# The first matrix of the experts loaded in runs of 16384 bytes by halves

## The chip, the cores and the metric

The kernel runs on one core of a Trainium2 chip. The metric is the device time of one execution in microseconds (us); lower is better. Single executions of this kernel lie within about 0.3% of each other.

## The reference

`reference` computes two transformer blocks on one sequence of 256 tokens with 1024 features, in float32. The first block has stick-breaking attention, an RWKV-7 time mix, gates and a feed-forward of width 2816. The second has a pooling mixer, a state-space mixer and, last, a mixture of 32 experts in 4 groups of 8, of which each token takes two. The part that this change touches is the mixture:

```
def expert_block(args):
    xb, e = args
    hu = xb @ w13[e]
    a_, b_ = jnp.split(hu, 2, axis=-1)
    return (jax.nn.silu(a_) * b_) @ w2[e]
```

`w13` is 1024 x 1024 for each expert (4 MB), `w2` is 512 x 1024 (2 MB). The weights of all 32 experts are read, 201 MB. The tokens' results are weighted, added to the residual, and a root-mean-square norm ends the computation.

## The kernel before

All engines run one program each, written out by hand, tied by semaphores. SyncE (SP) issues the loads of weights; TensorE (PE) multiplies; ScalarE and VectorE move results out of the banks.

The expert stage goes through 16 pairs of experts, p = 0 to 15, x = 0 and 1 within a pair. Each expert has room for 64 tokens; the two experts of a pair stand in the lower and the upper half of a bank. For one pair PE does `hidden(p)` (L1402 to 1415): for each k of 8 rows of the first matrix (a row is 128 input features; partition p holds features 8p to 8p + 7, so its eight rows lie in one run of 32768 bytes in memory), for two halves of the output and for x of 2, one matmul of 64 columns of tokens by 512 outputs. That is 8 matmuls for a row and 64 for a pair (L1413). Then come `combine` of the pair before (L1450), `turn_ac` (L1420), `turn_weights` (L1426) and `expert_out` (L1437, 32 matmuls with the second matrix). At odd p, `gather` (L1393) also fetches the tokens of the next two pairs.

The first matrix has one buffer for each x: the first in `ring`, the second in `arena`. So the next pair's matrix may be loaded only where this pair has been multiplied. `hidden` waits for the two rows of a quarter on semaphore `w13_full[c]`, c = 0 to 3, and gives each quarter back with `w13_used`. On SP, `next_w13(p)` (L657 to 662) waits for each of the four gifts in turn and issues two loads of 1 MB (L631), each of 128 partitions with a run of 8192 bytes. The second matrix has two sets of buffers, so `next_w2` (L664 to 668, loads at L637) is two pairs ahead: four loads of 1 MB a pair. All loads go through SP's one queue, in the order in which SP issues them. For p below 4 (`LEADING`), `next_w2(p)` follows `next_w13(p)`; from there on the second matrix's loads come one pair later, so that SP never waits long for them.

Pair 0 is loaded ahead, while the router is still at work: x = 1 first, with the second matrices of pairs 0 and 1, and x = 0 when the ring is free (L643 to 654).

ScalarE's `silu(p)` (L1936) waits until the whole first matrix has been used. A second form of the stage, for inputs where an expert has more than 64 tokens (PE's `Else` branch, L1494 to 1525), isn't run with these inputs.

Of the kernel before, what the change touches and what calls it, by code (L numbers as in the profile page):

```python
# [29 lines left out]
P = 128  # L30
SEQ = 256
NT = SEQ // P
D = 1024
KD = D // P
# [23 lines left out]
EF = 512  # L58
KE = EF // P
# [2 lines left out]
SLOT = 4096  # L62
CAP = 64
RING = 3
LEVELS = 6
NPAR = 3

# [243 lines left out]
def build(nc, A, out):  # L311
    BANK = plan_banks()
    ctx = ExitStack()
    with ctx:
        sems = {}

        def S(name):
            if name not in sems:
                sems[name] = ctx.enter_context(nc.semaphore(name))
            return sems[name]  # L320

        start = {}
# [13 lines left out]
        hT = sb("hT", [P, KD, SEQ])  # L336
# [220 lines left out]
        WHOLE_NORM = {0: 1, 1: 2, 2: 3, 6: 4}  # L557
        EP = EXPERTS // 2
        LEADING = 4
        w13_full = [S(f"w13_full{c}") for c in range(KD // 2)]  # L560
        w2_full = [[S(f"w2_full{q}{c}") for c in range(KE // 2)] for q in range(2)]
        base = ring[:, :, :].rearrange("p r w -> p (r w)")
        w13s = [[x.rearrange("p (k c) -> p k c", k=4) for x in two]
# [14 lines left out]
        def _(sp):  # L578
# [47 lines left out]
                    sp.dma_start(dst, src).then_inc(slot_full[r], 16)  # L626
                freed_by[r] = last

            def load_w13(p, c, x):
                e = p * 2 + x  # L630
                sp.dma_start(w13s[x][c // 2][:, 2 * (c % 2):2 * (c % 2) + 2, :],  # L631
                             w13_d[:, bass.ds(e, 1), 2 * c:2 * c + 2, :].rearrange("p e k c -> p (e k) c")
                             ).then_inc(w13_full[c], 16)

            def load_w2(p, q, c, x):
                e = p * 2 + x
# [7 lines left out]
            for x in (1, 0):  # L644
                if x == 0:
                    for c in range(KE // 2):
                        for y in range(2):
                            load_w2(1, 1, c, y)
                    for r in range(RING):
                        filled(sp, freed_by[r])  # L650
                for c in range(KD // 2):
                    load_w13(0, c, x)
                for c in range(KE // 2):
                    load_w2(0, 0, c, x)

            def next_w13(p):
                for c in range(KD // 2):
                    sp.wait_ge(S("w13_used"), p * 4 + (c + 1))  # L660
                    for x in range(2):
                        load_w13(p + 1, c, x)

            def next_w2(p, q, used):  # L664
                for c in range(KE // 2):
                    sp.wait_ge(S("w2_used"), used + (c + 1))
                    for x in range(2):
                        load_w2(p + 2, q, c, x)

            with sp.Fori(0, LEADING // 2) as it:  # L670
                for q in range(2):
                    next_w13(it * 2 + q)
                    next_w2(it * 2 + q, q, it * 4 + 2 * q)

            next_w13(LEADING)
            with sp.Fori(0, EP // 2 - 1 - LEADING // 2) as it:
                for q in range(2):
                    next_w13(it * 2 + (LEADING + 1 + q))
                    next_w2(it * 2 + (LEADING + q), q, it * 4 + 2 * (LEADING + q))
            for i in range(NT):  # L680
                for n in range(2):
                    if (i, n) != (1, 1):
                        sp.wait_ge(S("y_out"), 2 * i + n + 1)
                        sp.dma_start(out_tok[:, i, n * 512:(n + 1) * 512], xres[:, i, n * 512:(n + 1) * 512]).then_inc(S("stored"), 16)
# [4 lines left out]
        def _(pe):  # L689
# [708 lines left out]
            def both(b, x):  # L1398

                return bank[b][x * CAP:(x + 1) * CAP, 0:512]  # L1400

            def hidden(p, q, quads):  # L1402

                pe.wait_ge(S("hg"), quads * 4)
                if not isinstance(p, int) or p > 0:
                    pe.wait_ge(S("ac_turned"), p)
                    pe.wait_ge(S("w_turned"), p)
                for c in range(KD // 2):
                    pe.wait_ge(w13_full[c], p * 32 + 32)
                    for k in (2 * c, 2 * c + 1):  # L1410
                        for half in range(2):
                            for x in range(2):
                                last = mm(both(6 + half, x), hg[:, k, (2 * q + x) * CAP:(2 * q + x + 1) * CAP],  # L1413
                                          w13s[x][k // 4][:, k % 4, half * EF:(half + 1) * EF], start=(k == 0), stop=(k == KD - 1))
                    last.then_inc(S("w13_used"), 1)

            def turn_ac(p):
                pe.wait_ge(S("ac"), p + 1)
# [75 lines left out]
            with pe.Else():  # L1494

                clear_sums()
                with pe.Fori(0, EP // 2) as two:
                    for q in range(2):
                        it = two * 2 + q
                        for c in range(KD // 2):  # L1500
                            pe.wait_ge(w13_full[c], it * 32 + 32)
                        for x in range(2):
                            for i in range(NT):
                                for half in range(2):
                                    for k in range(KD):
                                        last = mm(bank[4 + 2 * i + half][:, 0:512], hT[:, k, i * P:(i + 1) * P],
                                                  w13s[x][k // 4][:, k % 4, half * EF:(half + 1) * EF], start=(k == 0), stop=(k == KD - 1))
                                    last.then_inc(S("hidden"), 1)
                            for i in range(NT):
                                pe.wait_ge(S("act_out"), it * 4 + (2 * x + i + 1))  # L1510
                                for f in range(KE):
                                    last = nc.tensor.transpose(bank[4 + 2 * i][:, f * P:(f + 1) * P],
                                                               ac[:, i, f * P:(f + 1) * P], ident)
                                last.then_inc(S("turns"), 1)
                            for c in range(KE // 2):
                                pe.wait_ge(w2_full[q][c], two * 32 + 32)
                            for i in range(NT):
                                pe.wait_ge(S("turned"), it * 4 + (2 * x + i + 1))
                                for n in range(2):
                                    for f in range(KE):  # L1520
                                        last = mm(bank[2 * i + n][:, 0:512], acT[:, i, f, :],
                                                  w2s[q][x][f // 2][:, f % 2, n * 512:(n + 1) * 512],
                                                  start=False, stop=False, skip_group_check=True)
                                if x == 1:
                                    last.then_inc(*((S("w13_used"), 4) if i == 0 else (S("w2_used"), 2)))

        @block.scalar
        def _(act):
# [397 lines left out]
            with act.If(many < 1):  # L1926
                def gathered(t, half, b):

                    act.wait_ge(S("gathered"), t * 4 + (2 * half + 1))
                    for k2 in range(2):  # L1930
                        k = 4 * half + k2
                        ins = A_(hg[:, k, :], bank[b][:, k2 * SEQ:(k2 + 1) * SEQ], ACT.Identity, bias=modc[:, 24 + k:25 + k],
                                 scale=modc[:, 32 + k:33 + k])
                    ins.then_inc(S("hg"), 1)

                def silu(p):  # L1936
                    act.wait_ge(S("w13_used"), p * 4 + 4)
                    A_(sa[:, 0, :], bank[6][:, :], ACT.Silu).then_inc(S("sa"), 1)  # L1938

                def turned(p):  # L1940
                    act.wait_ge(S("turns"), p + 1)
                    A_(acT[:, 0, :, :], bank[6][:, :].rearrange("p (f t) -> p f t", f=KE), ACT.Copy).then_inc(S("ac_turned"), 1)  # L1942

                def slots_out(p):
                    for n in range(2):
                        act.wait_ge(S("y_slots"), p * 2 + (n + 1))
                        A_(y_hi[n], y_out[:, n, :], ACT.Copy).then_inc(S("y_high"), 1)  # L1947

                def pair(p):
                    silu(p)  # L1950
                    turned(p)
                    slots_out(p)

                gathered(0, 0, 4)
                gathered(0, 1, 6)
                pair(0)
                with act.Fori(0, EP // 2 - 1) as it:
                    p = it * 2 + 1
                    silu(p)
                    gathered(it + 1, 0, 4)  # L1960
                    turned(p)
                    gathered(it + 1, 1, 4)
                    slots_out(p)
                    pair(it * 2 + 2)
                pair(EP - 1)
# [835 lines left out]
```

## Time and profile before

| | us |
|---|---|
| median of 3 runs | 1193.23 |
| lowest and highest | 1190.25, 1193.51 |
| the profiled execution | 1192.08 |
| its span, first to last instruction | 1190.3 |
| PE busy (share of the span) | 1111.1 (93%) |
| PE weight load busy | 765.3 (64%) |
| VectorE busy | 475.6 (40%) |
| ScalarE busy | 350.9 (29%) |

The profile is of one execution; its times count from the first instruction. Busy PE isn't PE at its peak, since matmuls overlap and their ends are modelled. The page shows the span in 40 slices of 29.8 us; a digit is the busy share of a slice in tenths, 9 is 90% or more. The DMA share is the mean over the core's 16 DMA engines of the time that their packets took; it can exceed 1 a little, as packets overlap. A row of the windows gives, for each engine, busy us and in brackets the instructions; then the granted TensorE clock, the DMA share and GB/s.

### The profile page before, as it was taken

The numbers are of one execution on the slowest core, as the hardware profiler recorded it, in microseconds if no ns is written. First come the engines' busy times: TensorE is split into PE (matmuls) and PEld (weight loads), VectorE is DVE, ScalarE is ACT, GpSimd is POOL, SyncE is SP. The second block draws the span as 40 slices with busy tenths as digits, with TensorE's granted clock in tenths as the row PEclk, the third lists the DMA queues.
The fourth block names the chain that finished last, engine by engine and source line by source line (L and its number), as shares of the span: only waits on it lengthen the run. The fifth ranks groups of instructions, "written<-read, shape, count | busy, mean of one in ns | idle before, by whom it ended". The sixth has DMA issues, their size and how long they took to land.

```text
span 1190.3 us, 16137 instructions
## 1 busy us (share of the span) xinstructions
PE 1111.1 (93%) x6673; PEld 765.3 (64%) x6673; DVE 475.6 (40%) x704; ACT 350.9 (29%) x502; POOL 41.7 (4%) x34
## 2 busy tenths in 40 slices
PE   6999999999999999999999999999989989898986
PEld 5996878778997999987798554434333434242422
DVE  4744243544576343445765734122212212121212
ACT  5622222115455343335654231101111101010102
POOL 0002210000020101100000000000000000000000
PEclk9999999999999999999998999999999999999999
DMA  9444256241353656465446687999999999999995
GB/s 324 165 174 139 81 174 212 72 142 71 142 198 121 212 158 197 147 242 179 141 170 213 251 343 286 418 420 420 420 421 421 421 420 422 419 422 419 422 419 204
DMA packets 95054, 316.69 MB, mean 266 GB/s; under 512 B 7878, under 2 KB 32790, under 8 KB 70294
## 3 DMA queue, kind: packets, MB, share of 16 engines
q1 hardware_dynamic: 93958, 313.19, 68.4%
q10 hardware_dynamic: 1040, 2.69, 0.7%
q8 instruction: 43, 0.70, 0.2%
q14 instruction: 13, 0.11, 0.0%
HBM read 314.81 MB, written 1.05 MB: 265 GB/s over the span
## 4 chain that ended last, share of the span: by engine, by line
PE 72%; DMA 20%; DVE 5%; ACT 2%; issue 1%; SPq 0%; POOL 0%; DVEq 0%; ACTq 0%
DMA arena<-in_w 19%; PE bank L1413 11%; PE bank L749 10%; PE bank L750 10%; PE bank L751 10%; PE bank L980 5%; PE bank L1437 4%; PE bank L735 4%; PE bank L726 3%; PE bank L909 2%; PE bank L1393 1%; PE bank L936 1%; PE bank L1450 1%; PE bank L696 1%; DVE arena L2262 1%
## 5 line engine op out<-in xcount | busy, mean ns | idle before, releaser
L1413 PE MATMUL bank<-ring,hT 128*64 128x512 f32 x512 | 226.9, 595 | 29.7 <-DMA arena<-in_w 28.5
L1413 PE MATMUL bank<-arena,hT 128*64 128x512 f32 x512 | 226.9, 595 | 0.0
L1413 PEld LDWEIGHTS bank<-ring,hT 128*64 128x64 f32 x512 | 67.8, 137 | 182.1 <-issue 130.8
L751 PE MATMUL bank<-h_high,ring_low 128*128 128x256 f32 x624 | 176.1, 282 | 0.0
L547 DVE TENSOR_TENSOR ring_low<-ring,hi_high 128x2048 fp32r<-128x2048 f32 (+2 forms) x58 | 125.9, 2216 | 102.9 <-ACT hi_high L1584 102.9
L749 PE MATMUL bank<-h_high,hi_high 128*128 128x256 f32 x528 | 150.8, 286 | 0.7 <-DVE h_low L2088 0.7
L750 PE MATMUL bank<-h_low,hi_high 128*128 128x256 f32 x528 | 149.9, 284 | 0.0
L1584 ACT ACTIVATE hi_high<-ring 128x2048 fp32r<-128x2048 f32 (+2 forms) x58 | 104.5, 1855 | 92.8 <-DMA ring<-in_w_ffn_up 35.6
L1437 PE MATMUL bank<-arena 128*64 128x512 f32 x384 | 113.3, 595 | 7.1 <-DVE hT L2689 6.6
L751 PEld LDWEIGHTS bank<-h_high,ring_low 128*128 128x128 f32 x624 | 119.3, 191 | 0.0
L2695 DVE TENSOR_TENSOR arena<-arena,bank 128x512 f32<-128x512 f32 x16 | 17.3, 1083 | 230.8 <-ACT arena L1938 230.8
L749 PEld LDWEIGHTS bank<-h_high,hi_high 128*128 128x128 f32 x528 | 100.1, 190 | 1.8 <-issue 1.7
L750 PEld LDWEIGHTS bank<-h_low,hi_high 128*128 128x128 f32 x528 | 100.5, 190 | 0.1
L1938 ACT ACTIVATE arena<-bank 128x512 f32<-128x512 f32 x16 | 9.6, 599 | 232.6 <-PE bank L1413 232.6
L1413 PEld LDWEIGHTS bank<-arena,hT 128*64 128x64 f32 x512 | 67.8, 137 | 0.0
L980 PEld LDWEIGHTS bank<-arena 128*128 128x128 f32 x512 | 58.7, 192 | 8.8 <-issue 6.9
L980 PE MATMUL bank<-arena 128*128 128x128 f32 x512 | 61.8, 278 | 0.9 <-issue 0.9
L1437 PEld LDWEIGHTS bank<-arena 128*64 128x64 f32 x384 | 35.1, 137 | 40.5 <-issue 39.4
L1437 PE MATMUL bank<-ring,arena 128*64 128x512 f32 x128 | 56.6, 595 | 4.3 <-ACT arena L1942 4.3
L2709 DVE SCALAR_TENSOR_TENSOR con<-bank,small,arena 128x512 f32<-128x512 f32 x32 | 24.0, 751 | 86.3 <-PE bank L1437 86.3
L1947 ACT ACTIVATE y_high<-con 128x512 fp32r<-128x512 f32 x32 | 20.2, 630 | 125.1 <-DVE con L2709 125.1
L726 PE MATMUL bank<-hT,ring 128*128 128x256 f32 x224 | 48.8, 379 | 0.0
(408 smaller groups left out, 1747.3 us busy)
## 6 DMA issues: line engine op xcount, KB each, us to landing
arena<-in_w SPq DMA_DIRECT2D x112, 1024.0 KB, 23.0
ring<-in_w SPq DMA_DIRECT2D x80, 1024.0 KB, 20.5
ring<-in_w_in SPq DMA_DIRECT2D x15, 2048.0 KB, 7.8
ring<-in_w_ada SPq DMA_DIRECT2D x12, 2048.0 KB, 8.1
ring<-in_w_ffn_gate SPq DMA_DIRECT2D x11, 1024.0 KB, 5.4
ring<-in_w_ffn_up SPq DMA_DIRECT2D x11, 1024.0 KB, 8.0
ring<-in_w_ffn_down SPq DMA_DIRECT2D x5, 2048.0 KB, 7.9
ring<-in_w_o SPq DMA_DIRECT2D x2, 2048.0 KB, 8.4
```

Source lines behind the costliest of these rows:

```text
L547: return eng.tensor_tensor(ring_lo[:, r, c0:c1], ring[:, r, c0:c1], high_of(n)[:, c0:c1].bitcast(F32), ALU.subtract)
L726: last = mm(ps[:, j * SEQ:(j + 1) * SEQ], w[:, k, c:c + P], hT[:, k, :], start=(k == 0), stop=(k == KD - 1))
L735: last = mm(ps[:, 0:512], lhs[k][:, i * P:(i + 1) * P], w[:, k, 0:512], start=(k == 0), stop=(k == nk - 1))
L749: mm(ps, a[0], b[0], start=start, stop=False)
L750: mm(ps, a[0], b[1], start=False, stop=False)
L751: return mm(ps, a[1], b[0], start=False, stop=stop)
L909: last = mm(ps[32 * j:32 * j + 32, 0:512], cb[:, k, :], w[:, k, :], start=(kk == 0), stop=(kk == 1))
L980: last = mm(ps[:, j * P:(j + 1) * P], left(4 * q + j), right(4 * q + j), start=True, stop=True)
L1413: last = mm(both(6 + half, x), hg[:, k, (2 * q + x) * CAP:(2 * q + x + 1) * CAP], w13s[x][k // 4][:, k % 4, half * EF:(half + 1) * EF], st ...
L1437: last = mm(both(4 + n, x), acT[:, 0, f, x * CAP:(x + 1) * CAP], w2s[q][x][f // 2][:, f % 2, n * 512:(n + 1) * 512], start=(f == 0), stop= ...
L1584: A_(high_of(n)[:, f], ring[:, r, f], ACT.Copy).then_inc(S("high"), 1)
L2709: V.scalar_tensor_tensor(y_out[:, n, :], bank[4 + n][:, :], slot_gate[:, 0:1], g2[:, n * 512:(n + 1) * 512], ALU.mult, ALU.mult).then_inc( ...
```

## The change

The first matrix is loaded and waited for in halves of four rows (two semaphores instead of four): two loads of 2 MB for a half, with runs of 16384 bytes. PE still gives back by quarters, and SP waits for two gifts before each half. Two refills differ. The first one (pair 1) goes in steps of 1, 1, 2, 2 and 2 rows, and pair 0 gives its rows back in the same five steps. The last one (pair 15) goes by quarters of two rows. In both, PE still waits for four rows at once: `w13_count` is the count that each half's semaphore has reached when all its loads have landed. SP's loops of the first pairs and of the last ones are written out. PE's branch for crowded experts is reshaped with the same work.

```diff
+EARLY_ROWS = (0, 1, 2, 4, 6, KD)
+QUARTERS = (0, 2, 4, 6, KD)
+EARLY = len(EARLY_ROWS) - 1
...
-        w13_full = [S(f"w13_full{c}") for c in range(KD // 2)]
+        w13_full = [S(f"w13_full{c}") for c in range(2)]
+
+        def w13_count(p, c):
+
+            if isinstance(p, int) and p == 0:
+                return 32
+            last = 32 if isinstance(p, int) and p == EP - 1 else 0
+            return p * 32 + (32 * sum(4 * c <= a < 4 * c + 4 for a in EARLY_ROWS[:-1]) + last)
+
+        def w13_back(p):
+
+            return EARLY if isinstance(p, int) and p == 0 else p * 4 + EARLY
...
-            def load_w13(p, c, x):
+            def load_w13(p, k0, k1, x):
                 e = p * 2 + x
-                sp.dma_start(w13s[x][c // 2][:, 2 * (c % 2):2 * (c % 2) + 2, :],
-                             w13_d[:, bass.ds(e, 1), 2 * c:2 * c + 2, :].rearrange("p e k c -> p (e k) c")
-                             ).then_inc(w13_full[c], 16)
+                sp.dma_start(w13s[x][k0 // 4][:, k0 % 4:k0 % 4 + k1 - k0, :],
+                             w13_d[:, bass.ds(e, 1), k0:k1, :].rearrange("p e k c -> p (e k) c")).then_inc(w13_full[k0 // 4], 16)
...
-                for c in range(KD // 2):
-                    load_w13(0, c, x)
+                for c in range(2):
+                    load_w13(0, 4 * c, 4 * c + 4, x)
...
+            def by_rows(p, rows, used):
+                for n in range(len(rows) - 1):
+                    sp.wait_ge(S("w13_used"), used + n + 1)
+                    for x in range(2):
+                        load_w13(p + 1, rows[n], rows[n + 1], x)
+
             def next_w13(p):
-                for c in range(KD // 2):
-                    sp.wait_ge(S("w13_used"), p * 4 + (c + 1))
+                for c in range(2):
+                    sp.wait_ge(S("w13_used"), p * 4 + (EARLY - 4 + 2 * c + 2))
                     for x in range(2):
-                        load_w13(p + 1, c, x)
+                        load_w13(p + 1, 4 * c, 4 * c + 4, x)
...
-            with sp.Fori(0, LEADING // 2) as it:
-                for q in range(2):
-                    next_w13(it * 2 + q)
-                    next_w2(it * 2 + q, q, it * 4 + 2 * q)
+            by_rows(0, EARLY_ROWS, 0)
+            next_w2(0, 0, 0)
+            for p in range(1, LEADING):
+                next_w13(p)
+                next_w2(p, p % 2, 2 * p)
 
             next_w13(LEADING)
-            with sp.Fori(0, EP // 2 - 1 - LEADING // 2) as it:
+            with sp.Fori(0, EP // 2 - 2 - LEADING // 2) as it:
                 for q in range(2):
                     next_w13(it * 2 + (LEADING + 1 + q))
                     next_w2(it * 2 + (LEADING + q), q, it * 4 + 2 * (LEADING + q))
+            next_w13(EP - 3)
+            next_w2(EP - 4, 0, 2 * (EP - 4))
+            by_rows(EP - 2, QUARTERS, EARLY + 4 * (EP - 3))
+            next_w2(EP - 3, 1, 2 * (EP - 3))
...
-                for c in range(KD // 2):
-                    pe.wait_ge(w13_full[c], p * 32 + 32)
-                    for k in (2 * c, 2 * c + 1):
-                        for half in range(2):
-                            for x in range(2):
-                                last = mm(both(6 + half, x), hg[:, k, (2 * q + x) * CAP:(2 * q + x + 1) * CAP],
-                                          w13s[x][k // 4][:, k % 4, half * EF:(half + 1) * EF], start=(k == 0), stop=(k == KD - 1))
-                    last.then_inc(S("w13_used"), 1)
+                rows = EARLY_ROWS if isinstance(p, int) and p == 0 else QUARTERS
+                for k in range(KD):
+                    if k % 4 == 0:
+                        pe.wait_ge(w13_full[k // 4], w13_count(p, k // 4))
+                    for half in range(2):
+                        for x in range(2):
+                            last = mm(both(6 + half, x), hg[:, k, (2 * q + x) * CAP:(2 * q + x + 1) * CAP],
+                                      w13s[x][k // 4][:, k % 4, half * EF:(half + 1) * EF], start=(k == 0), stop=(k == KD - 1))
+                    if k + 1 in rows:
+                        last.then_inc(S("w13_used"), 1)
...
                 def silu(p):
-                    act.wait_ge(S("w13_used"), p * 4 + 4)
+                    act.wait_ge(S("w13_used"), w13_back(p))
```

## Rows read from the trace of the kernel before

**Rows 1.** The page: the 40 slices of the span, and the largest queue.
```profile
PE   6999999999999999999999999999989989898986
DMA  9444256241353656465446687999999999999995
GB/s 324 165 174 139 81 174 212 72 142 71 142 198 121 212 158 197 147 242 179 141 170 213 251 343 286 418 420 420 420 421 421 421 420 422 419 422 419 422 419 204
...
q1 hardware_dynamic: 93958, 313.19, 68.4%
```

**Rows 2.** Busy time by window, 420 us of the expert stage.
```profile
745.00:1165.00 420.00, 380.50 (x1855) 158.56 (x1855) 90.05 (x145) 50.55 (x87) 0.00 (x0) 1.00 1.01 420
```

**Rows 3.** The chain of waits, one cycle: start us, us, what.
```profile
1048.91 25.54 DMA arena<-in_w
...
1074.49 3.68 PE bank L1413 x16
...
1078.84 25.54 DMA arena<-in_w
```

**Rows 4.** SyncE's timeline after a refill: start us, us, engine, line, operation.
```profile
1140.50 8.49 SPq L637 DMA_DIRECT2D arena<-in_w  x4
```

**Rows 5.** Windows and the timeline at the stage's start.
```profile
723.00:732.00 9.00, 7.91 (x52) 4.85 (x52) 4.10 (x10) 3.33 (x5) 0.00 (x0) 1.00 0.09 36
732.00:734.00 2.00, 2.00 (x12) 0.71 (x10) 0.00 (x0) 0.00 (x0) 0.00 (x0) 1.00 0.72 184
734.00:763.00 29.00, 28.53 (x128) 10.11 (x126) 4.59 (x7) 2.46 (x4) 0.00 (x0) 1.00 1.01 422
...
727.64 0.64 PE L1413 MATMUL bank<-ring,hT 128*64 128x512 f32 x1 [1.09 <-DVE hT L2689]
729.41 0.59 PE L1413 MATMUL bank<-ring,hT 128*64 128x512 f32 x1
731.13 0.59 PE L1413 MATMUL bank<-ring,hT 128*64 128x512 f32 x1
731.51 0.36 SPq L631 DMA_DIRECT2D ring<-in_w  x1
734.91 0.33 SPq L631 DMA_DIRECT2D ring<-in_w  x1
```

**Rows 6.** SyncE's timeline, the refill during pair 1.
```profile
757.05 0.33 SPq L631 DMA_DIRECT2D ring<-in_w  x1
760.48 0.33 SPq L631 DMA_DIRECT2D ring<-in_w  x1
```

**Rows 7.** DMA queues (packets, MB, share of 16 engines) in 865:1165, 660:664 and 642:652.
```profile
DMA packets 17329, 126.15 MB, mean 420 GB/s; under 512 B 1931, under 2 KB 1931, under 8 KB 1931
q1 hardware_dynamic: 17328, 126.14, 101.3%
...
DMA packets 776, 1.60 MB, mean 401 GB/s; under 512 B 0, under 2 KB 0, under 8 KB 775
q1 hardware_dynamic: 775, 1.59, 103.1%
q8 instruction: 1, 0.02, 1.6%
...
DMA packets 1780, 3.61 MB, mean 361 GB/s; under 512 B 29, under 2 KB 29, under 8 KB 1778
q1 hardware_dynamic: 1778, 3.58, 96.2%
```

**Rows 8.** The chain of waits at the end, and the last window with DMA.
```profile
1164.26 3.65 PE bank L1413 x16
1167.91 2.06 PE bank L1450 x8
...
1171.10 7.09 PE bank L1437 x32
...
1172.00:1174.00 2.00, 2.00 (x12) 0.72 (x10) 0.00 (x0) 0.00 (x0) 0.00 (x0) 1.00 0.22 90
```

More of the change, by code:

```diff
@@ L1496, in _ @@
                 clear_sums()
-                with pe.Fori(0, EP // 2) as two:
-                    for q in range(2):
[L1499 to L1525, printed above, removed]
@@ new lines, in every_token @@
+                def every_token(it, q, turn):
+                    for c in range(2):
+                        pe.wait_ge(w13_full[c], w13_count(it, c))
+                    for x in range(2):
+                        for i in range(NT):
+                            for half in range(2):
+                                for k in range(KD):
+                                    last = mm(bank[4 + 2 * i + half][:, 0:512], hT[:, k, i * P:(i + 1) * P],
+                                              w13s[x][k // 4][:, k % 4, half * EF:(half + 1) * EF], start=(k == 0), stop=(k == KD - 1))
+                                last.then_inc(S("hidden"), 1)
+                        for i in range(NT):
+                            pe.wait_ge(S("act_out"), it * 4 + (2 * x + i + 1))
+                            for f in range(KE):
+                                last = nc.tensor.transpose(bank[4 + 2 * i][:, f * P:(f + 1) * P],
+                                                           ac[:, i, f * P:(f + 1) * P], ident)
+                            last.then_inc(S("turns"), 1)
+                        for c in range(KE // 2):
+                            pe.wait_ge(w2_full[q][c], turn * 32 + 32)
+                        for i in range(NT):
+                            pe.wait_ge(S("turned"), it * 4 + (2 * x + i + 1))
+                            for n in range(2):
+                                for f in range(KE):
+                                    last = mm(bank[2 * i + n][:, 0:512], acT[:, i, f, :],
+                                              w2s[q][x][f // 2][:, f % 2, n * 512:(n + 1) * 512],
+                                              start=False, stop=False, skip_group_check=True)
+                            if x == 1:
+                                last.then_inc(*((S("w13_used"), EARLY if isinstance(it, int) and it == 0 else 4) if i == 0 else (S("w2_used"), 2)))
@@ L1527, in _ @@
+                every_token(0, 0, 0)
+                every_token(1, 1, 0)
+                with pe.Fori(0, EP // 2 - 2) as two:
+                    for q in range(2):
+                        every_token(two * 2 + (2 + q), q, two + 1)
+                every_token(EP - 2, 0, EP // 2 - 1)
+                every_token(EP - 1, 1, EP // 2 - 1)
         @block.scalar
```

## The prediction

> **What bounds the kernel now.** I read the page first. The slices of the span show the DMA row at 9 and 417 to 422 GB/s from slice 25 to 38, while PE falls to 8 or 9 tenths [rows 1]. So the last 450 us are the expert stage, and its transfers run without a pause. One window over 420 us of it puts a number on that: DMA share 1.01, 420 GB/s, PE busy 380.5 of 420 us at a granted clock of 1.00 [rows 2]. A pair of experts is 12.6 MB (8.4 MB first matrix, 4.2 MB second), so it costs 12.58/0.4205 = 29.9 us of transfer.
>
> Second the chain of waits: one cycle is issue at 1048.91, 25.54 us of DMA, 3.68 us of 16 matmuls, next issue 0.3 us later, 29.9 us in all, and the next cycle begins at 1078.84 [rows 3]. It reads as a loop of PE, SP and DMA, but the share of 1.01 says the queue is never empty: the 25.5 us are mostly waiting behind other loads. The SyncE timeline shows it: the four loads of the second matrix after the refill take 8.49 us to issue where 1.3 us would do, so the queue is full and holds SP back [rows 4]. The bound is the queue's bytes per us. An edit counts only if it moves one of three things: when the queue starts to run without gaps, how fast it moves bytes, what stands behind the last landing.
>
> **The start of the stretch.** The DMAs are idle from about 724 to 732.3 (share 0.09 over 9 us). Pair 0's first matmul starts at 727.64, its matmuls 9 and 17 at 729.41 and 731.13, the first refill is issued at 731.51, and the share is 0.72 over 732 to 734, so data flows from about 732.3, 0.8 us after the issue [rows 5]. The change gives back row 0 after 8 matmuls instead of rows 0 and 1 after 16, so the first issue comes 731.13 - 729.41 = 1.7 us earlier, at about 729.8, data at 730.5. Row 0 is 1.05 MB or 2.5 us of transfer, to 733.0; row 1 is issued at about 731.5, data at 732.3, no gap; rows 2 and 3 are issued at 734.91 as before, data at 735.7, when row 1 ends at 735.6: a gap of 0.1. Rows 0 and 1 go in runs of 4096 bytes, 16 more packets for each engine at 9 ns (below) is 0.15 us. Left: 1.7 - 0.1 - 0.15 = 1.4 us.
>
> Does a coarser refill lose it again? Pair 1's and the next second-matrix loads are 12.6 MB, moved from 732 to 763 [rows 5]; they now end at about 761.6. The next load was issued at 757.05 and is now released with the fourth row, where the old kernel issued at 760.48 [rows 6]. With 0.8 us to the data that is 761.2. It just fits; if the queue runs faster than I think, a gap of some tenths opens here, and it would cap the start's gain at 763.0 - 761.2 = 1.8 us. The other refills have more room. In the steady state, with T the landing of a pair's last rows, the queue holds that pair's second matrix (10 us) and the first half of the next pair, released by T + 1 at the latest (10 us more). The second half, now released after 32 matmuls instead of 16, is issued at about T + 8, 12 us before the queue would run out. So I cost "back by halves" inside the stretch at 0. If that cover were gone, each of 13 pairs would lose its 3.4 us of 16 matmuls.
>
> **The rate.** Pairs 2 to 14 load their first matrix in runs of 16384 bytes: 13 pairs x 4 = 52 DMAs of 2 MB for 104 of 1 MB. No row shows such runs on this queue. What a packet costs beside its bytes must come from two sizes. In 300 us of the stretch 17,328 packets carried 126.14 MB at a share of 101.3%; 1,931 are under 512 bytes (16 completion writes for each of 121 DMAs), so 15,398 hold 8192 bytes: 1.013 x 300 x 16 / 15,398 = 315.8 ns each. In 4 us of a load with 2048-byte rows 775 packets took 103.1%: 85.1 ns; in 10 us of another, 1778 took 96.2%: 86.6 ns [rows 7]. The slope from 85.1 ns gives 37.5 ns per 1024 bytes and a fixed 8.2 ns; from 86.6, 10.2 ns; by wall time instead of share (82.6 and 311.7 ns), 6.2 ns. I take 9. An engine saves 8 packets and one completion write per 2 MB, 9 x 9 = 81 ns: 52 x 81 ns = 4.2 us, with 2.9 and 4.8 us from 6.2 and 10.2 ns. The wide ends: 0, if bytes alone bind; and 8.5 us from the page's whole queue. That end is 68.4% of 16 x 1190.3 us less 7,761 us for the big packets, 5,266 us for some 66,300 others of 1,687 bytes mean, 79.4 ns, hence 18.1 ns fixed [rows 1, 7]. Those hold many tiny ones, so the row with 2048-byte packets is nearer. Pair 0's load by halves lands long before 727.6 with the DMAs idle after it: 0.
>
> The Trainium skill speaks against a gain here ("DMA: Bandwidth & Descriptors", Where 436 GB/s comes from): it says that for loads from HBM the HBM side, about 358 GB/s a core, binds. That would make longer runs worthless; the 420 GB/s of [rows 2] already lies above it, so the trace doesn't agree for a core alone. The same page (Why small descriptors are slow) puts a packet's overhead at about 3 cycles beside one per 32 bytes, some 1.2% of an 8192-byte packet; the estimate from that is 0.6% of the 260 us in which those 109 MB move, 1.5 us for my 4.2 us, and the sum would be about +0.5 us.
>
> **The end.** Pair 15's last quarter lands at 1164.2; then 3.65 us for its 16 matmuls, 2.06 for the combine, the turn until 1171.10, 7.09 for the second matrix, and the norm [rows 8]. The change has one semaphore for four rows, also in the refill issued by quarters: rows 4 and 5 now wait for rows 6 and 7. So 32 matmuls stand behind that landing. Matmuls 1 to 9 to 17 are 1.72 us apart [rows 5], so 16 more are 3.4 us. The second matrix's last load is no shield: it ends by 1174 at the latest (share 0.22 over 1172 to 1174) and its second half is wanted at 1171.10 + 3.5 = 1174.6. Nothing hides the 3.4 us. Issuing the last refill by quarters brings nothing: the queue is full then.
>
> Everything else is small: two fewer waits per pair on PE, SP's loops written out (it waits most of the time), ScalarE's silu waits for the same matmul as before, and the branch for crowded experts isn't run.
>
> **Sum** against the profiled execution, 1192.08 us (span 1190.3): -1.4 (start) - 4.2 (rate) + 3.4 (end) = -2.2 us. The median of the runs is 1193.23, 1.15 above the profiled one, and the same difference from it gives 1191.0.
>
> **Rivals.**
> (1) The longer runs bring nothing, because bytes bind, or because the queue cuts them to 8192 bytes again. For: the share doesn't tell overhead from a byte limit. Against: in [rows 7] packets of 2048 bytes moved at 361 and 401 GB/s beside 420, so a cost per packet exists at least down there. Sum -1.4 + 3.4 = +2.0, 1195.2; if the start's gain is lost in the gap at 761 too, +3.4, 1196.6. This is the case on the slower side: the end's 16 matmuls outweigh the start, and it decides as soon as the rate saves under 2.0 us, that is under 4.3 ns per packet.
> (2) Fixed cost of 18.1 ns: -8.5 - 1.4 + 3.4 = -6.5, 1186.7.
> (3) A 16384-byte packet is slower than two of 8192. For: the instruction loads of that size are the only ones, and one took 1.6% of 16 x 4 us = 1.0 us [rows 7] against 2 x 316 ns. Against: they go elsewhere and share the engines with another queue. At full size 52 x 8 x 0.39 us = +162 us, 1357, which I don't believe; it takes only 4 ns more per long packet than two short ones to pass +3.6.
> (4) The halves starve the queue, 13 x 3.4 us = +44, 1238. Against it the 12 us of cover above.
>
> **Chances.** Forecast 0.52 (its own range -4.0 to -0.5: 1189.2 to 1192.7), rival 1 0.27, rival 2 0.13, rival 3 0.06, rival 4 0.02. The measurement tells about 0.3%, 3.6 us, from no change. Faster by more: rival 2 and the fast end of the forecast, 0.13 + 0.11 = 0.24. Slower by more: rivals 3 and 4 and a third of rival 1, 0.17. Within: 0.59. Range 1187.0 to 1196.4.
>
> **What would show it.** Start: first refill near 729.8 and data near 730.5. Rate: packets of 16384 bytes, half as many for the first matrix, and above 420 GB/s in the stretch (a pair in 29.5 us, not 29.9); if still 420, rival 1; under 420, rival 3. Share below 1 anywhere between 761 and the end: rival 4 or the small gap. End: 7.1 us of matmuls between the last landing of the first matrix and the combine. The prediction is wrong if the pair's period stays 29.9 us or if the last rows don't wait together.

## The result

The changed kernel is slower: 1194.78 us against 1191.82 us before, medians of 20 runs each, ratio 1.0028 with a 95% interval of 1.0019 to 1.0037, so +3.3 us (2.3 to 4.4). I had forecast 2.2 us less.

The page of the changed kernel: its span, the 40 slices and the largest queue.

```profile
span 1193.0 us, 15830 instructions
...
DMA  9443256231363655555435787999999999999993
GB/s 323 170 174 141 82 166 212 72 142 71 142 209 117 205 186 168 194 195 211 162 123 206 284 365 271 418 425 425 425 377 425 425 426 425 425 425 426 424 420 138
DMA packets 87278, 316.69 MB, mean 265 GB/s; under 512 B 7014, under 2 KB 31926, under 8 KB 69942
...
q1 hardware_dynamic: 86182, 313.19, 67.3%
```

Beside [rows 1] two things stand out. The steady slices have 425 GB/s where they had 420, with 7,776 fewer packets on the queue: the longer runs stay whole and do move faster. But one slice in the middle, 865 to 895 us, has 377.

The chain of waits of the changed kernel, one steady cycle and the end (start us, us, what).

```profile
983.67 7.11 PE bank L1438 x32
...
991.47 21.75 DMA arena<-in_w
1013.22 0.04 issue
1013.26 7.11 PE bank L1438 x32
...
1139.58 22.36 DMA arena<-in_w
1161.95 0.04 issue
1161.99 8.60 PE bank L1438 x32
1170.60 2.06 PE bank L1476 x8
...
1173.78 7.09 PE bank L1463 x32
```

A cycle is 1013.26 - 983.67 = 29.59 us; it was 29.93 [rows 3]. At the end there are 8.60 us of matmuls behind the last landing where there were 3.65 [rows 8].

Profiled executions differ by up to 5.6 us in when pair 0's first matmul starts (725.14 to 730.70), also between kernels that are the same up to there. So I count from there (call it H) and compare three distances. "Last landing" is the landing of pair 15's last rows, "end" the last step of the chain. The last column is the timed effect, from the ratio's interval and 1192 us.

| kernel | last landing - H | matmuls behind it | end - H | timed, us on before |
|---|---|---|---|---|
| before | 436.58 | 3.65 | 460.15 | |
| changed | 435.12 | 8.60 | 463.65 | +3.3 (2.3 to 4.4) |
| tail_only | 436.4 | 7.09 | 463.5 | +4.3 (2.6 to 6.0) |
| start_only | 436.91 | 3.65 | 460.5 | +1.3 (-0.2 to 2.9) |
| last_by_quarters | 436.33 | 3.65 | 460.1 | -0.6 (-2.3 to 1.1) |
| middle_only | not in the chain | 3.65 | 458.3 | -1.2 (-2.9 to 0.5) |
| first_by_quarters | 434.55 | 7.09 | 461.65 | +2.7 (1.3 to 4.1) |
| turn_by_quarters | 436.49 | 3.65 | 460.1 | -1.2 (-2.6 to 0.1) |
| turn_two | 432.74 | 3.65 | 456.3 | -4.2 (-5.8 to -2.4) |
| turn_two_rows | 434.48 | 5.35 | 459.8 | -3.5 (-5.1 to -1.7) |

In the profiled pair the change is 463.65 - 460.15 = +3.5 us: the last landing 1.46 us earlier, 4.95 us more matmuls behind it. That agrees with the +3.3 timed. The timed column takes each kernel against runs of the kernel before that were timed beside it. In middle_only TensorE waited for the second matrix's last load too, 0.17 us, so the landing of the rows isn't in its chain. Two questions follow: why only 1.5 us of the 5.6 that I had counted on (1.4 and 4.2) reach the last landing, and what the end costs.

### The profile page after: what moved, and what is told of

It reads as the page before. It is cut to its first block, busy times and chain, and to the rows that moved or that the text cites. A ratio compares the mean times of both kernels' runs of the same rounds, so it can differ in the third digit from the quotient of the medians.

```text
span 1193.0 us, 15830 instructions
## 1 busy us (share of the span) xinstructions
PE 1116.0 (94%) x6673; PEld 767.6 (64%) x6673; DVE 475.4 (40%) x704; ACT 350.8 (29%) x502; POOL 41.7 (3%) x34
## 4 chain that ended last, share of the span: by engine, by line
PE 75%; DMA 17%; DVE 5%; ACT 2%; issue 1%; SPq 0%; POOL 0%; DVEq 0%; ACTq 0%
DMA arena<-in_w 16%; PE bank L1438 14%; PE bank L773 10%; PE bank L775 10%; PE bank L774 10%; PE bank L1004 5%; PE bank L1463 4%; PE bank L759 4%; PE bank L750 3%; PE bank L1417 2%; PE bank L933 2%; PE bank L960 1%; PE bank L1476 1%; PE bank L720 1%; DVE arena L2294 1%
## 5 line engine op out<-in xcount | busy, mean ns | idle before, releaser
L1438 PE MATMUL bank<-ring,hT 128*64 128x512 f32 x512 | 232.6, 611 | 27.6 <-DMA arena<-in_w 26.5
L1438 PE MATMUL bank<-arena,hT 128*64 128x512 f32 x512 | 232.6, 611 | 0.0
L1438 PEld LDWEIGHTS bank<-ring,hT 128*64 128x64 f32 x512 | 70.7, 141 | 182.6 <-issue 144.3
L1438 PEld LDWEIGHTS bank<-arena,hT 128*64 128x64 f32 x512 | 70.8, 141 | 0.0
```

## The experiments

All but those built on the kernel before take the changed kernel with one thing different. `EARLY_ROWS` are the steps of pair 1's refill, `MID_ROWS` those of pairs 2 to 14 (of 1 MB, or of 2 MB by halves), `step` the rows for which TensorE waits at once. For this they have four semaphores again, one for each quarter. "Theory" in an expectation is what I held when I wrote it, "rival" the other outcome that the run could show.

**The end alone (tail_only)**, on the kernel before:

```diff
-                for c in range(KD // 2):
-                    pe.wait_ge(w13_full[c], p * 32 + 32)
+                step = 4 if isinstance(p, int) and p == EP - 1 else 2
+                for k in range(KD):
+                    if k % step == 0:
+                        for c in range(k // 2, (k + step) // 2):
+                            w13_wait(pe, p, c)
```

> The kernel before with one thing of the change: in pair 15 alone TensorE waits for four rows at once (the loads stay quarters of 8192-byte runs). Theory: the last landing stays where it was (436.6 us after pair 0's first matmul) and 32 matmuls stand behind it instead of 16; the wait before them grows from about 1.3 to 4 us and the granted clock falls to 0.5 behind it as in the changed kernel, so 8.6 us instead of 3.65: +5.0 us on the kernel before. Rival (my prediction's sizing): clock unchanged, 7.1 us: +3.4. Second rival: the end is not where the time goes, within 1 us of the kernel before.

Measured: +4.3 us (2.6 to 6.0), and in the profile +3.3 to the end. The interval holds both expectations, 5.0 and 3.4. Waiting for four rows in one pair of sixteen costs more than all that the change wins elsewhere. The chain of tail_only at the end:

```profile
1163.24 0.14 issue
1163.38 7.09 PE bank L1455 x32
```

7.09 us and not 8.6: the size of the prediction, not that of my new theory. But the theory's condition wasn't met either. In this execution the low clock came at the first four rows, behind a wait of 6.03 us. It made their matmuls longer, and so the wait ahead of the last four rows was only 1.30 us, not 4. The run therefore doesn't tell what the clock does behind a long wait (windows; TensorE's clock is the third number from the right):

```profile
1150.00:1155.00 5.00, 1.59 (x4) 0.59 (x6) 0.00 (x0) 0.00 (x0) 0.00 (x0) 0.50 1.01 421
1163.00:1171.00 8.00, 7.62 (x35) 3.15 (x36) 0.00 (x0) 0.50 (x1) 0.00 (x0) 1.00 1.00 413
```

**The start alone (start_only)**, on the kernel before:

```diff
-EARLY_ROWS = (0, 2, 4, 6, KD)
+EARLY_ROWS = (0, 1, 2, 4, 6, KD)
```

> The kernel before with pair 1's refill in steps of 1, 1, 2, 2, 2 rows, all else by quarters. The first issue comes 1.9 us earlier. Theory: the steps of one row (4096-byte runs, 512 KB loads) move at about 315 GB/s instead of 420, as in the changed kernel between 730 and 736 us, which takes 1.5 of the 1.9 us back: -0.4 us. Rival (my prediction): they move at nearly 410 GB/s and -1.4 us or more arrives at the last landing.

Measured: +1.3 us (-0.2 to +2.9); last landing not earlier but 0.3 us later. The windows of start_only:

```profile
730.00:732.00 2.00, 2.00 (x12) 0.72 (x10) 0.00 (x0) 0.00 (x0) 0.00 (x0) 1.00 0.70 174
732.00:734.00 2.00, 2.00 (x12) 0.61 (x10) 0.00 (x0) 0.00 (x0) 0.00 (x0) 1.00 0.99 397
734.00:736.00 2.00, 2.00 (x12) 0.68 (x10) 0.00 (x0) 0.00 (x0) 0.00 (x0) 1.00 0.95 328
736.00:738.00 2.00, 2.00 (x12) 0.72 (x10) 0.00 (x0) 0.00 (x0) 0.00 (x0) 1.00 1.00 352
738.00:750.00 12.00, 11.53 (x48) 4.37 (x46) 1.80 (x3) 1.19 (x2) 0.00 (x0) 1.00 1.01 420
750.00:754.00 4.00, 4.00 (x22) 1.34 (x20) 1.44 (x3) 0.63 (x1) 0.00 (x0) 1.00 0.92 354
```

Data starts about 1.8 us earlier, but for 6 us it moves at 328 to 397 GB/s, and at 750 to 754 us the rate falls again to 354 with a share of 0.92, where the kernel before has none of it [rows 5]. There the queue has run ahead of the next load, that of the second matrix, which TensorE releases at about 750 us whatever the start was. 4 us x (420 - 354) GB/s is 0.26 MB or 0.6 us, and the slow steps (6 us at a mean of 359) cost about 0.9. Windows of 22 and of 34 us that begin at H show the bytes themselves, first for the kernel before, then for start_only, then for the changed kernel:

```profile
727.64:749.64 22.00, 21.53 (x94) 7.87 (x96) 3.04 (x5) 1.51 (x3) 0.00 (x0) 1.00 0.79 317
727.64:761.64 34.00, 33.53 (x150) 11.89 (x152) 5.83 (x9) 2.77 (x5) 0.00 (x0) 1.00 0.87 354
```
```profile
727.47:749.47 22.00, 21.53 (x94) 7.87 (x96) 3.04 (x5) 1.51 (x3) 0.00 (x0) 1.00 0.86 333
727.47:761.47 34.00, 33.53 (x150) 11.89 (x152) 5.83 (x9) 2.77 (x5) 0.00 (x0) 1.00 0.90 354
```
```profile
726.83:748.83 22.00, 21.53 (x94) 7.86 (x96) 3.03 (x5) 1.50 (x3) 0.00 (x0) 1.00 0.86 328
726.83:760.83 34.00, 33.53 (x150) 11.89 (x152) 5.82 (x9) 2.76 (x5) 0.00 (x0) 1.00 0.91 355
```

After 22 us start_only is ahead by 22 x (333 - 317) GB/s = 0.35 MB, 0.8 us of transfer. After 34 us it is ahead by nothing, and the changed kernel by about 0.1 us. So the early start is used up within the first pair's loads, before any later stage can lose it.

**Short runs with a full queue (mid_one_row)**, on the kernel before:

```diff
-MID_ROWS = (0, 2, 4, 6, KD)
+MID_ROWS = (0, 1, 2, 3, 4, 5, 6, 7, KD)
```

> The kernel before with each refill of pairs 2 to 14 in loads of one row (512 KB, runs of 4096 bytes), TensorE's waits by quarters as before. It measures what a 4096-byte packet costs when the queue is full. Theory (fixed cost about 9 ns a packet and completion write): a pair takes 0.67 us longer than 29.93, about 410 GB/s. Rival: the 315 to 350 GB/s seen at the start belong to the run length itself; then a pair takes about 33 us and the time is +40 us or more.

One execution: 1199.51 us, and in it the last landing is 443.23 us after H, 6.65 us later, 0.51 us a pair. A window of mid_one_row:

```profile
900.00:1000.00 100.00, 91.72 (x454) 39.75 (x450) 19.63 (x32) 12.65 (x22) 0.00 (x0) 1.00 1.02 413
```

Two thirds of these bytes go in runs of 4096 bytes, and still 413 GB/s. So the low rates at the start (328 to 397 GB/s above, 326 and 309 in the changed kernel's windows 732 to 734 and 734 to 736 us) aren't the run's length. They come with loads of 512 KB issued one at a time into a nearly empty queue; what slows them there was not taken apart.

**The order's turn moved (lead_to_end)**:

```diff
-            for p in range(1, LEADING):
-                next_w13(p)
-                next_w2(p, p % 2, 2 * p)
...
+            with sp.Fori(0, EP // 2 - 2) as it:
+                for q in (1, 2):
+                    next_w13(it * 2 + q)
+                    next_w2(it * 2 + q, q % 2, it * 4 + 2 * q)
+            next_w13(EP - 3)
```

> The changed kernel, but the second matrix stays two pairs ahead until the last refill, so that the place where the order of the two loads turns over is no longer at pair 4 to 5 but at the refill by quarters. Theory: the changed kernel's DMAs run dry for 2.9 us before the first half of pair 6 is issued at 872.54, because at that turn only the half-sized refill is left in the queue; with the turn moved the share stays near 1 and the last landing comes 2.5 to 2.9 us earlier: +3.3 - 2.7 = +0.6 us on the kernel before. Rival: a gap opens at the new turn instead, or the loads are issued later, and the time stays at +3.3.

Measured: +5.0 us (3.1 to 6.9), slower than the theory and the rival. "The gap" is the stretch of 2.9 us in which the changed kernel's DMAs run dry near 872 us; middle_only below shows it. Here it is gone: between 800 and 1100 us each window of 50 us has 424 to 426 GB/s at a share of 1.00 or 1.01, and the DMAs finish about 442 us after H instead of 444. But pair 14's first matrix now stands behind one more second matrix and lands 1138.29 - 725.14 = 413.2 us after H, 8 us later than the changed kernel's 405.2. From there the end is TensorE's own work: the second half of pair 14 and all of pair 15, whose 64 matmuls never wait for a load (chain of lead_to_end):

```profile
1138.33 7.09 PE bank L1449 x32
...
1155.76 13.73 PE bank L1449 x64
```

A gap closed in the wrong place only moves the bound.

**Pair 15 by quarters (last_by_quarters)**:

```diff
-                    if k % 4 == 0:
+                step = 2 if isinstance(p, int) and p == EP - 1 else 4
...
+                    if k % step == 0:
```

> The changed kernel, but in pair 15 TensorE waits for each quarter of two rows, as the loads are issued. Theory: 16 matmuls behind the last landing at the full clock, 3.65 instead of 8.6 us: -5.0 on the changed kernel, -1.7 us on the kernel before. Rival: the second matrix's last load, which lands about 9 us after it, takes over as the last wait, and only 3 us are won: +0.3.

Measured: -0.6 us (-2.3 to +1.1) on the kernel before, so 3.9 us below the changed kernel. The end is undone by this alone, and what is left of the change is no gain that the timing can tell from zero. My theory had 1.7 us. The profile says where most of them went: the last landing is hardly earlier than before (436.33 against 436.58), because the DMAs fell short three times, by 1.1 us between 868 and 874 us, 1.0 us between 880 and 884 and 1.0 us between 902 and 906 (shares of 0.77, 0.79, 0.92; 0.71, 0.82; 0.66, 0.87 in windows of 2 us against 1.01). The second matrix's landing shows in the chain as 0.01 us at 1173.08: near, but not the bound.

**Only the halves (middle_only)**: `EARLY_ROWS` by quarters and pair 15 waited for by quarters.

```diff
-EARLY_ROWS = (0, 1, 2, 4, 6, KD)
+EARLY_ROWS = (0, 2, 4, 6, KD)
...
+                step = 2 if isinstance(p, int) and p == EP - 1 else 4
```

> The changed kernel with both ends undone: pair 1 refilled by quarters, pair 15 waited for by quarters; only the halves of pairs 2 to 14 are left. Theory: 13 pairs x 0.33 us = 4.3 us from the rate, 1.5 to 2.9 us of it lost again where the queue runs dry near 871 us, as the refill by halves comes too late where the order of the two loads turns over: last landing 1.5 to 2.8 us earlier than before, time -1.4 to -2.8 us on the kernel before. Rival: the rate saves nothing that arrives, 0. A gap at 750 us should be absent, as the refill of pair 1 starts as late as before.

Measured: -1.2 us (-2.9 to +0.5), in the profile -1.8. A window of it, and below the same of the changed kernel and of the kernel before:

```profile
870.00:880.00 10.00, 8.87 (x42) 2.75 (x40) 0.00 (x0) 0.00 (x0) 0.00 (x0) 1.00 0.80 315
```
```profile
870.00:880.00 10.00, 8.99 (x44) 2.79 (x40) 0.00 (x0) 0.00 (x0) 0.00 (x0) 1.00 0.72 287
```
```profile
870.00:880.00 10.00, 8.67 (x44) 3.55 (x45) 0.68 (x1) 0.78 (x2) 0.00 (x0) 1.00 1.01 421
```

This is the slice of 377. The DMAs stand still for 2 to 3 us once, and the steady cycles on both sides are full. SyncE's timeline shows why, changed kernel first, then the kernel before:

```profile
872.54 0.36 SPq L645 DMA_DIRECT2D ring<-in_w  x1
```
```profile
863.88 0.35 SPq L631 DMA_DIRECT2D ring<-in_w  x1
868.85 0.33 SPq L631 DMA_DIRECT2D ring<-in_w  x1
```

Pair 5 is where the second matrix stops being loaded ahead of the first. At this one place nothing stands in the queue behind pair 5's last half, and pair 6's first load must be issued before that half has moved. By quarters it was issued at 863.88. By halves it has to wait until pair 5's first four rows have landed (863.5) and been multiplied. At 7.1 us for 32 matmuls that would have been 870.6; it took until 872.3, as the granted clock was low behind a wait of 2.33 us. So a part of this gap, some 1.7 us, came with the clock. In last_by_quarters the clock was at 1.00 there, the same load was issued 144.0 us after H instead of 145.7 (870.20 - 726.21 against 872.54 - 726.83), and the DMAs lost 1.1 us at this place instead of 2.9. Changed kernel, windows and TensorE's timeline:

```profile
864.00:868.00 4.00, 4.00 (x14) 1.26 (x12) 0.00 (x0) 0.00 (x0) 0.00 (x0) 0.59 0.98 418
...
863.55 0.64 PE L1438 MATMUL bank<-ring,hT 128*64 128x512 f32 x1 [2.33 <-DMA arena<-in_w]
```

**One refill at the turn by quarters (turn_by_quarters)**:

```diff
+            by_rows(LEADING + 1, QUARTERS, EARLY + 4 * LEADING)
+            next_w2(LEADING, 0, 2 * LEADING)
+            next_w13(LEADING + 2)
+            next_w2(LEADING + 1, 1, 2 * (LEADING + 1))
```

> middle_only, with the one refill at the turn (pair 6, given back during pair 5) in quarters of 8192-byte runs. Theory: its first quarter is issued about 3.5 us earlier than the half was, before the queue is empty; the share stays at 1 between 860 and 880 us and the whole gain of the rate but one pair's arrives: 12 x 0.33 = 4.0 us, -4.0 us on the kernel before, 1.5 to 2.5 us below middle_only. Rival: the gap isn't due to the late release; it stays or moves to the next refill, and the time equals middle_only's.

Measured: -1.2 us (-2.6 to +0.1), the same as middle_only. The theory of -4.0 us missed. The rival was right that the gap moves, to the very next refill:

```profile
902.00:904.00 2.00, 2.00 (x12) 0.71 (x10) 0.00 (x0) 0.00 (x0) 0.00 (x0) 1.00 0.85 348
904.00:906.00 2.00, 2.00 (x12) 0.58 (x9) 0.00 (x0) 0.00 (x0) 0.00 (x0) 1.00 0.14 57
906.00:908.00 2.00, 2.00 (x12) 0.72 (x10) 0.00 (x0) 0.00 (x0) 0.00 (x0) 1.00 0.54 131
```

Pair 7's first half was issued at 906.21, when four rows of pair 6 had been multiplied; pair 5 has the gathers behind it, so pair 6 starts late.

**Two refills by quarters (turn_two)**:

```diff
-            next_w13(LEADING + 2)
+            by_rows(LEADING + 2, QUARTERS, EARLY + 4 * (LEADING + 1))
```

> middle_only, with two refills in quarters, those of pairs 6 and 7, since with one the queue ran dry at the refill after it (904 to 907 us). Theory: no gap is left; 11 pairs x 0.33 = 3.6 us arrive at the last landing, -3.6 us on the kernel before (0.997). Rival: TensorE's own work of pairs 5 to 7 is what releases the rows too late, and a gap of 1 to 3 us stays whatever the step: -1 to -2 us.

Measured: ratio 0.9965 (0.9951 to 0.998), -4.2 us; last landing 432.74 us after H, 3.84 us earlier than before. No gap is left in its windows, so the late release at the turn was what the changed kernel lost in the middle. It is faster than the kernel before and the changed one:

```profile
745.00:1165.00 420.00, 386.77 (x1869) 162.50 (x1869) 90.04 (x146) 50.56 (x87) 0.00 (x0) 0.99 1.01 424
...
866.00:886.00 20.00, 19.16 (x90) 8.68 (x87) 2.09 (x3) 2.22 (x4) 0.00 (x0) 0.91 1.01 420
896.00:916.00 20.00, 19.53 (x94) 7.58 (x92) 3.88 (x6) 2.22 (x4) 0.00 (x0) 1.00 1.01 419
```

**The start undone in the changed kernel (first_by_quarters)**:

```diff
-EARLY_ROWS = (0, 1, 2, 4, 6, KD)
+EARLY_ROWS = (0, 2, 4, 6, KD)
```

> The changed kernel with pair 1 refilled by quarters instead of 1, 1, 2, 2, 2 rows. Theory: the early steps bring nothing that arrives, as the kernel with them alone showed (+1.3 us, interval -0.2 to +2.9, and its last landing not earlier): within 1 us of the changed kernel, +3.3 on the kernel before. Rival (my prediction): +1.4 us more than the changed kernel, +4.7.

Measured: +2.7 us (1.3 to 4.1), 0.6 below the changed kernel, with overlapping intervals. The early steps bring nothing there either.

**The start added to the best one (turn_two_rows)**: turn_two with `EARLY_ROWS = (0, 1, 2, 4, 6, KD)`.

> turn_two with pair 1's refill in steps of 1, 1, 2, 2, 2 rows. Theory: the early start is lost before pair 4, as the small loads go into a nearly empty queue at about 350 GB/s and the next load, released by TensorE at about 750 us, comes late for it: the last landing is within 0.5 us of turn_two's 432.7 us after pair 0's first matmul, -3.5 to -4.2 us on the kernel before. Rival (my prediction's step): 1.4 us more arrive, 431.3 us, -5.3.

Measured: -3.5 us (-5.1 to -1.7), with the last landing at 434.48, 1.7 us later than turn_two's. I had allowed 0.5; the miss is to the side of "brings nothing". It isn't bytes: over the 432 us from H both kernels moved 419 GB/s. The landing alone was late in this execution, TensorE waited 2.31 us for it, and the 16 matmuls behind it took 5.35 us at a mean granted clock of 0.57 (1163 to 1167 us). Three pairs of kernels now agree that the one-row steps win no time: start_only with the kernel before, the changed kernel with first_by_quarters, and this one with turn_two.

**The clock at the end (warm_last, warm_three)**: extra matmuls before the last four rows.

```diff
+                        if WARM and k == 4 and isinstance(p, int) and p == EP - 1:
+                            pe.wait_ge(S("y_slots"), 2 * (EP - 1))
+                            keep_busy(bank[4], WARM)
```

> The changed kernel with 6 extra matmuls (3.6 us) that fill TensorE's wait before the last four rows of pair 15; their result isn't used. Theory: the changed kernel's 32 matmuls took 8.60 us because the granted clock stood at 0.50 for 3.4 us after an idle wait of 4 us; with the wait filled they take 7.1 us, -1.5 us on the changed kernel. Rival: the kernel with only pair 15's wait changed had them at 7.09 us without any filling, so the low clock doesn't always fall there, and the mean gain is under 0.7 us.

> As warm_last, with 3 extra matmuls instead of 6: those six ran 5.4 us and overran the last landing by about 2.5 us. Three take 2.7 us and end before it. Theory: the 32 matmuls after the landing take 7.1 us at a granted clock of 1.00, and the mean falls by up to 1.5 us against the changed kernel. Rival: they take 7.1 us in most executions anyway: within 0.7 us of the changed kernel's +3.3.

warm_last: +5.2 us (3.0 to 7.4). The six took 5.35 us and overran the landing, so it says nothing of the clock. warm_three:

```profile
1161.87 2.77 PE bank L732 x6
1164.64 0.12 issue
1164.76 7.09 PE bank L1455 x32
```

Its matmuls took 7.09 us, but the time is +2.9 us (1.5 to 4.2), 0.4 below the changed kernel: the rival. The 1.5 us of low clock are real in the changed kernel's profile; how often they fall there in other executions these runs don't tell. In first_by_quarters they didn't, with nothing to fill the wait (2.89 us, then 7.09 us).

## Why the prediction was wrong, step by step

Two terms of the sum failed, the halves inside the stretch at 0 and the start at -1.4, and together they turned the sign. A third, the end at +3.4, was too small for the profiled execution.

- **The bound**: right for the changed kernel and all but two of the others: the end is the last landing plus what stands behind it. In lead_to_end TensorE's own work took over, and in middle_only the second matrix's landing held TensorE up by another 0.17 us.
- **Rate, -4.2 us**: right. The cycle shrank by 29.93 - 29.59 = 0.34 us for 4 DMAs, 83 to 85 ns each against my 81; for 13 pairs 4.3 us. The cost that I took from 2048- and 8192-byte packets [rows 7] held at 16384, and at 4096 it was 0.51 us a pair where I later expected 0.67. One figure of the working is wrong: 37.5 ns is the slope per 1000 bytes, per 1024 it is 38.5; the fixed 8.2 ns goes with that and stands. My estimate from the overhead in the Trainium skill ("DMA: Bandwidth & Descriptors", Why small descriptors are slow) was 1.5 us; the traces show nearly three times that. The limit of about 358 GB/s for loads from HBM (the Trainium skill, same page, Where 436 GB/s comes from) is passed by this core alone, at 425.
- **Start, -1.4 us**: failed, measured 0. The earlier issue was right: 1.9 us, against 1.7 forecast (728.81 - 726.83 against 731.51 - 727.64). Two terms were missing. I charged the one-row loads by the packet cost of a full queue, but they run into an empty one at 317 GB/s (732 to 736 us of the changed kernel). And I asked at 761 us whether the next load comes in time, not at 750, where the second matrix's release by TensorE is just as fixed. There start_only fell to 354 GB/s at a share of 0.92; the changed kernel, which had lost more by then, had 381 GB/s at a share of 1.00. After 34 us nothing of the head start was left in either.
- **Halves inside the stretch, 0**: failed, and it is the largest single step. I worked out the cover of 12 us for the steady state, where 10 us of second matrix lie in the queue, and applied it to all 13 pairs. At the turn from pair 5 to 6 that second matrix isn't there. The code names that place, and one row of SyncE's timeline would have shown the time of the load after it. It cost 2.9 us in the changed kernel's profile (share 0.72 instead of 1.01 over 10 us), some 1.7 of them by the low clock; turn_two, without it, has its last landing 3.84 us earlier, where 11 pairs at 0.33 us make 3.6. My rival 4 had the mechanism but priced it for every pair or none.
- **End, +3.4 us**: right in kind. 3.44 us where the clock stayed up (tail_only: 7.09 for 3.65), 4.95 us in the changed kernel's profile, because there the same matmuls took 8.60 us at the low clock. That it can be low there was no term of mine. By the timed runs the end is worth 3.9 us (last_by_quarters against the changed kernel) or 4.3 (tail_only), between the two.
- **The sum** with these sizes: 0 - 4.3 + 2.9 + 4.9 = +3.5 us, the profiled difference; with the end at 3.4 it is +2.0, a little under the interval. The gap alone turns the forecast -2.2 us into +0.7. The median of 1194.78 us lies within the range of times that I gave, but I had forecast a gain against the kernel before, and it is a loss.

## What to carry to other kernels

Here the coarser transfer gained about 9 ns a packet, many times over, and its price was paid only at places where the queue's order or length changes: the turn between two orders and the last landing. Work out the cover for each such place by itself; an argument from the steady state says nothing of them. Keep the coarse step where the queue is full, and wait and refill by quarters at the other places: that is turn_two, 4.2 us faster than before. Steps finer than a quarter won nothing at the start.

## What the runs showed of the hardware

- One core alone moved 413, 420 and 425 GB/s with two thirds of the bytes in runs of 4096, 8192 and 16384 bytes, the queue being full; and 317 GB/s with 512 KB loads issued one by one into an empty queue.
- A landing can come well after the mean share has fallen. In the changed kernel the mean share was 0.27 in the window 870 to 872 us, yet pair 5's last half was seen to land at 873.30.
- Behind waits of 2.3 to 2.9 us TensorE's granted clock fell in some cases and in others not. In the changed kernel it was low behind waits of 2.33 us (to 863.55) and 2.79 us (to 1161.99): windows of 4 us show a mean of 0.59 and 0.61, so for most of them it stood at the lower of its two levels, 1.2 GHz, and 32 matmuls took 8.8 and 8.60 instead of 7.1 us. Behind 2.59 us (to 1152.11) it stayed at 1.00, and so it did in first_by_quarters behind 2.89 us. In the kernel before, the wait ahead of a quarter of the last pair was 1.33 us, and the clock stayed at 1.00. TensorE's timeline and windows of the changed kernel, then of first_by_quarters, then a window of the kernel before:

```profile
1152.11 0.61 PE L1438 MATMUL bank<-ring,hT 128*64 128x512 f32 x1 [2.59 <-DMA arena<-in_w]
1161.99 1.12 PE L1438 MATMUL bank<-ring,hT 128*64 128x512 f32 x1 [2.79 <-DMA arena<-in_w]
...
1152.00:1156.00 4.00, 3.89 (x19) 1.61 (x21) 0.00 (x0) 0.00 (x0) 0.00 (x0) 1.00 1.02 422
1162.00:1166.00 4.00, 4.00 (x12) 1.28 (x14) 0.00 (x0) 0.00 (x0) 0.00 (x0) 0.61 1.02 422
```
```profile
1159.87 0.61 PE L1455 MATMUL bank<-ring,hT 128*64 128x512 f32 x1 [2.89 <-DMA arena<-in_w]
...
1159.00:1163.00 4.00, 3.13 (x16) 1.37 (x18) 0.00 (x0) 0.00 (x0) 0.00 (x0) 1.00 1.02 426
```
```profile
1160.00:1164.00 4.00, 2.93 (x14) 0.72 (x10) 0.00 (x0) 0.00 (x0) 0.00 (x0) 1.00 1.00 416
```

So a longer wait can cost TensorE something on top of itself, here 1.5 and 1.7 us over 32 matmuls. How often it does is left open, as is what decides it.
